# Attention scores of two heads at a time on TensorE row halves, with the work around them moved

**Profile.** One profiled execution on the slowest core, in us unless ns is written; L12 is line 12 of the kernel. 1 busy time (PEld: TensorE's weight loads), 2 busy tenths in 40 slices (PEclk: granted clock), 3 DMA queues, 4 the chain that ended last, 5 costly groups with the idle time before them and its releaser, 6 DMA issues.

```text
span 850.1 us, 14441 instructions; the slowest of 8 cores (845.1 to 850.1 us)
## 1 busy us (share of the span) xinstructions
PE 837.9 (99%) x6220; PEld 676.1 (80%) x6220; DVE 506.7 (60%) x778; ACT 316.9 (37%) x466; POOL 72.0 (8%) x100
## 2 busy tenths in 40 slices
PE   8999999999999999999999999999999999999996
PEld 6777777777777777667667778798789899999995
DVE  5966444434434454755676798634635554586787
ACT  5532112121121212333344458424333341765573
POOL 0800000000000000000002000003537100000000
PEclk9999999999999999999999999999999999999998
DMA  8322122221122222221223323859678679999992
GB/s 259 95 75 75 53 72 75 76 71 62 67 75 75 75 75 75 75 63 62 75 75 126 99 74 105 273 167 268 168 248 257 236 216 316 273 311 310 314 313 107
DMA packets 51103, 125.13 MB, mean 147 GB/s; under 512 B 4379, under 2 KB 22955, under 8 KB 50751
## 3 DMA queue, kind: packets, MB, share of 16 engines
q1 hardware_dynamic: 47808, 112.31, 41.4%
q0 software_dynamic: 2944, 11.19, 5.2%
q10 hardware_dynamic: 288, 0.72, 0.4%
HBM read 119.29 MB, written 4.91 MB: 146 GB/s over the span
## 4 chain that ended last, share of the span: by engine, by line
PE 87%; DVE 7%; ACT 3%; DMA 2%; issue 1%; DVEq 0%; SPq 0%; ACTq 0%
PE ps L669 15%; PE ps L676 14%; PE ps L677 14%; PE ps L999 9%; PE ps L751 6%; PE ps L755 6%; PE ps L756 6%; PE ps L978 2%; DMA w_low_full<-in_w_stream 2%; PE ps L1013 2%; PE ps L942 2%; PE ps L955 1%; PE ps L956 1%; DVE w_low_half L1320 1%; PE ps L989 1%; PE ps L981 1%
## 5 line engine op out<-in xcount | busy, mean ns | idle before, releaser
L676 PE MATMUL ps<-u_half,w_low_half 128*128 128x352 bf16 (+4 forms) x768 | 231.2, 314 | 0.9 <-DVE u_half L1341 0.7
L677 PE MATMUL ps<-u_half,w_low_half 128*128 128x352 bf16 (+4 forms) x736 | 219.9, 312 | 0.0
L1320 DVE TENSOR_TENSOR w_low_half<-w_low_full,w_high 128x1024 bf16<-128x1024 f32 x106 | 134.4, 1271 | 70.1 <-ACT w_high L1070 70.0
L669 PE MATMUL ps<-u,w_high 128*128 128x352 f32 (+4 forms) x768 | 151.4, 338 | 1.0 <-ACT u L1104 1.0
L1070 ACT ACTIVATE w_high<-w_low_full 128x1024 fp32r<-128x1024 f32 x106 | 110.7, 1050 | 59.9 <-DMA w_low_full<-in_w_stream 59.9
L669 PEld LDWEIGHTS ps<-u,w_high 128*128 128x128 f32 x768 | 124.5, 189 | 7.3 <-ACT w_high L1091 1.4
L676 PEld LDWEIGHTS ps<-u_half,w_low_half 128*128 128x128 bf16 x768 | 75.1, 98 | 48.1 <-issue 1.7
L755 PE MATMUL ps<-u_half,w_low_half 128*128 128x352 bf16 x336 | 104.4, 318 | 0.0
L756 PE MATMUL ps<-u_half,w_low_half 128*128 128x352 bf16 x336 | 102.6, 313 | 0.0
L751 PE MATMUL ps<-u,w_high 128*128 128x352 f32 x336 | 101.2, 382 | 0.0
L1148 ACT ACTIVATE act_tmp<-act_tmp 128x704 f32<-128x704 f32 x22 | 17.4, 791 | 217.7 <-DVE act_tmp L1396 211.6
(11 more groups left out here) (386 smaller groups left out, 1176.5 us busy)
## 6 DMA issues: line engine op xcount, KB each, us to landing
w_low_full<-in_w_stream SPq DMA_DIRECT2D x139, 512.0 KB, 4.1
hid_full<-in_w_stream SPq DMA_DIRECT2D x31, 512.0 KB, 9.9
u_full<-in_w_stream SPq DMA_DIRECT2D x18, 512.0 KB, 9.5
x_full<-in_w_stream SPq DMA_DIRECT2D x14, 512.0 KB, 9.0
gates_full<-in_w_stream SPq DMA_DIRECT2D x5, 512.0 KB, 5.0
x_full<-in_x SPq DMA_DIRECT2D x6, 352.0 KB, 8.9
out_k<-hid_full POOLq DMA_DIRECT2D x1, 1284.0 KB, 7.5
w_low_full<-in_w_stream SPq DMA_DIRECT2D x4, 256.0 KB, 8.6
```

The costliest lines, as they stand in the source:

```text
L669: pe.matmul(out, w[0], act[:, k, 0, cols], start=first, stop=False)
L676: pe.matmul(out, w[1], act16[:, k, 1, cols], start=False, stop=False)
L677: return pe.matmul(out, w[2], act16[:, k, 0, cols], start=False, stop=last)
L1320: low = dve.tensor_tensor(tile_low[SLOT[t]], tile_raw[SLOT[t]], tile_high[SLOT[t]].bitcast(F32), ALU.subtract)
```

**Starting point.**

- median of 3 runs: 851.67 us (851.5 to 852.4)
- the profiled execution, its own time: 851.94 us
- its span, slowest core: 850.1 us
- TensorE (PE) busy: 837.9 us, 99% of the span
- VectorE (DVE) busy: 506.7 us, 60%
- ScalarE (ACT) busy: 316.9 us, 37%
- DMA share, GB/s, 602 to 637 us: 0.75, 197
- DMA share, GB/s, 637 to 683 us (PE clock 0.96): 0.73, 232
- DMA share, GB/s, 746 to 806.5 us: 0.99, 312
- PE busy in the last 8.0 us: 1.20 us

**Task.**

```python
def block(x, l, mix_fn):
    x = ffn_half(x, g_ffn1[l], w1_gate[l], w1_up[l], w1_down[l])      # x + 1/2 * SwiGLU(rms(x))
    u = rms_norm(x, g_mix[l])
    qkv, z, qm, gates = split_proj(u, w_in[l])                        # one projection
    a_out, b_out, c_out, states = mix_fn(qkv, z, qm)
    x = x + merge(a_out, b_out, c_out, gates, w_oa[l], w_ob[l], w_oc[l], w_out[l])
    x = ffn_half(x, g_ffn2[l], w2_gate[l], w2_up[l], w2_down[l])
    return x, states

# branch A, for each of 3 dilation groups (window 128/512/2048, dilation 1/4/16), 4 heads of 64:
scores = jnp.einsum('brnqhd,brnkhd->brnhqk', qb, kk) * (1.0 / math.sqrt(dh))
logits = jnp.where(mask, scores + bias, NEG_INF)
lse = jax.nn.logsumexp(logits, axis=-1)
o = jnp.einsum('brnhqk,brnkhd->brnqhd', jnp.exp(logits - lse[..., None]), vv)
# groups of one head slot are weighted by softmax of their lse, which makes one softmax over all keys
```

**Modification.**

- The scores of heads 2c and 2c+1 are made together, one dilation group after each of the jobs s = 10c, 10c+1 and 10c+2: per group a matmul on rows 0 to 63 of TensorE's array for one head and one on rows 64 to 127 for the other, into two banks. VectorE adds the biases group by group; both softmaxes follow; the transposes come after jobs 10c+6 and 10c+8, the weighted sum after job 10c+10.
- GpSimd loads and masks the bias rows group by group, those of heads 2 and 3 together.
- The sample token's transposes move from s = 4 to 7 and its weighted sum from 7 to 9. The two parts of the own tokens' u are made at s = 6 and 7 in place of 7 and 8.
- Seven of the first 16 gates are made in parts in place of six.
- The sums of squares behind the last two RMS norms: in place of one reduction over six features during the last job, running sums of two operands after the jobs before.
- Two more buffers for the tile stream: the first tile's worth of x (from gate tile 11 on) and a part of the gates (from the fifth tile of the second FFN on).

```diff
@@ -207,10 +208,13 @@
 
 
 PACE = 5
-HEAD_SCORES = tuple(PACE * h for h in range(HG))
-HEAD_TURN = tuple(PACE * h + 4 for h in range(HG))
-PAIR_WEIGH = tuple(PACE * h + 6 for h in range(1, HG, 2))
-SELF_SCORES, SELF_TURN, SELF_WEIGH = 1, 4, 7
+PAIR_SCORES = tuple(2 * PACE * c for c in range(HG // 2))
+SCORE_BANKS = ((4, 5), (6, 4), (5, 6))
+HEAD_EXP = tuple(2 * PACE * (h // 2) + 2 + h % 2 for h in range(HG))
+HEAD_NORMAL = tuple(2 * PACE * (h // 2) + 3 + h % 2 for h in range(HG))
+HEAD_TURN = tuple(2 * PACE * (h // 2) + 6 + 2 * (h % 2) for h in range(HG))
+PAIR_WEIGH = tuple(2 * PACE * c + 10 for c in range(HG // 2))
+SELF_SCORES, SELF_TURN, SELF_WEIGH = 1, 7, 9
 MEM_SCORES, MEM_TURN, MEM_WEIGH = 22, 28, 31
 FIRST_PARTS = 2
...
-G_SLOT = RING + 8
-
-SLOT_FROM = (0,) * RING + (T_K + 2, T_OB + 4, T_GU2 + 8, T_GU2 + 9, T_Z + HEAD_SCORES[3] + 6, T_Z + PAIR_WEIGH[1] + 7,
-                           T_Z + 4, T_OB + 5, T_MEMK)
-SLOT_UNTIL = (NT,) * G_SLOT + (T_QM,)
+G_SLOT, B_SLOT, G2_SLOT = RING + 8, RING + 9, RING + 10
+
+SLOT_FROM = (0,) * RING + (T_K + 2, T_OB + 4, T_GU2 + 8, T_GU2 + 9, T_Z + PAIR_SCORES[1] + 8, T_Z + PAIR_WEIGH[1] + 7,
+                           T_Z + 4, T_OB + 5, T_MEMK, T_Z + PAIR_SCORES[1] + 9, T_GU2 + 4)
+SLOT_UNTIL = (NT,) * G_SLOT + (T_QM, NT, NT)
 SLOT_AFTER = {X_SLOT: LATE_FEATURES[-1], M_SLOTS[0]: FILL + MEM_WEIGH, M_SLOTS[1]: FIRST["gate2"] - 1, M_SLOTS[2]: FIRST["gate2"] - 1,
-              K_SLOT: FILL + HEAD_SCORES[3], V_SLOT: FILL + PAIR_WEIGH[1], U_SLOTS[0]: FIRST["z"] - 1,
-              U_SLOTS[1]: FILL + MEM_WEIGH}
+              K_SLOT: FILL + PAIR_SCORES[1] + NG - 1, V_SLOT: FILL + PAIR_WEIGH[1], U_SLOTS[0]: FIRST["z"] - 1,
+              U_SLOTS[1]: FILL + MEM_WEIGH, B_SLOT: FILL + PAIR_SCORES[1] + NG - 1, G2_SLOT: FIRST["out"] - 1}
 
 
 def in_parts(t):
 
     if T_GATE <= t < T_POOL:
-        return (t - T_GATE) % PACE in (2, 3)
+        return t - T_GATE in (2, 3, 4, 12, 13, 14, 15)
     if T_POOL < t < T_OB:
         return (t - T_POOL) % 2 == 1
     return t >= T_DOWN2 or t >= T_GU2 and (t - T_GU2) % 2 == 0
...
@@ -331,7 +335,7 @@
     for j, (job, t) in enumerate(zip(JOBS, fetch)):
         room = None
         if job.kind in ("qm", "gate"):
-            room = 1 if j - FILL > HEAD_TURN[-1] + 1 or (j - FILL) % PACE >= PACE - 2 else 0
+            room = 1 if j - FILL > HEAD_TURN[-1] or (j - FILL) % (2 * PACE) in (6, 7, 9) else 0
...
@@ -536,7 +540,10 @@
         gates_half_flat = gates_half[:, :, :].rearrange("p n t -> p (n t)")
         tile_low.append(gates_half_flat[:, 2 * g_at:2 * g_at + TILE])
         tile_high16.append(gates_half_flat[:, 2 * g_at + TILE:2 * g_at + 2 * TILE])
-        assert g_at + 2 * TILE <= 3 * KD * NOWN and len(tile_raw) == len(SLOT_FROM)
+        tile_raw += [x_flat[:, 0:TILE], tile_raw[G_SLOT]]
+        for views in (tile_high, tile_low, tile_high16):
+            views += [None, views[G_SLOT]]
+        assert g_at + 2 * TILE <= 3 * KD * NOWN and len(tile_raw) == len(SLOT_FROM) and TILE <= KD * NOWN
 
         gates_rounded_flat = gates_rounded[:, :, :].rearrange("p n t -> p (n t)")
 
...
@@ -632,6 +639,10 @@
                 elif n == U_SLOTS[1]:
                     sp.wait_ge(sem("weighed"), HG // 2)
                     sp.wait_ge(sem("m_weighed"), 1)
+                elif n == B_SLOT:
+                    sp.wait_ge(sem("topped"), HG)
+                elif n == G2_SLOT:
+                    sp.wait_ge(job_taken, FIRST["out"])
                 elif n in M_SLOTS:
...
@@ -776,22 +787,27 @@
                                      start=True, stop=True)
                 last.then_inc(sem("v_meaned"), 1)
 
-            def head_scores(h):
-                if h == 0:
+            def pair_scores(c, g):
+
+                if g:
+                    pe.wait_ge(sem("biased"), 2 * NG * c + (1, 3)[g - 1])
+                elif c:
+                    pe.wait_ge(sem("turned_taken"), 6 * c)
+                else:
                     pe.wait_ge(job_taken, FIRST["v"])
                     pe.wait_ge(sem("rooted"), 4)
                     pe.wait_ge(sem("mem_rooted"), 1)
                     pe.wait_ge(sem("v_rooted"), 2)
-                else:
-                    pe.wait_ge(sem("turned_taken"), 3 * h)
-                part = slice(DH * (h % 2), DH * (h % 2) + DH)
-                for g in range(NG):
-                    last = pe.matmul(ps[:, 4 + g, 0:KEYS[g]], q[part, 2 * g + h // 2, 0:P],
-                                     kt[part, h // 2, KT_AT[g]:KT_AT[g] + KEYS[g]], start=True, stop=True)
+                for half in range(2):
+                    part = slice(DH * half, DH * half + DH)
+                    last = pe.matmul(ps[:, SCORE_BANKS[g][half], 0:KEYS[g]], q[part, 2 * g + c, 0:P],
+                                     kt[part, c, KT_AT[g]:KT_AT[g] + KEYS[g]], start=True, stop=True)
                 last.then_inc(sem("scored"), 1)
 
             def head_turn(h):
                 pe.wait_ge(sem("normal"), h + 1)
+                if h % 2:
+                    pe.wait_ge(sem("turned_taken"), 3 * h)
                 for n in range(LG_W // P):
                     last = pe.transpose(ps[:, 4 + n // 4, n % 4 * P:(n % 4 + 1) * P],
                                         logits[:, h % 2, n * P:(n + 1) * P], ident[:, :])
@@ -899,7 +915,7 @@
 
             def own_stat(n, bank):
 
-                pe.wait_ge(sem("summed2"), n + 1)
+                pe.wait_ge(sem("summed2"), OWN_SUMS * (n + 1))
                 pe.matmul(ps[:, bank, 0:NOWN], mean[:, :], ssum[:, n * NOWN:(n + 1) * NOWN], start=True, stop=False)
                 for d in (KD - 2, KD - 1):
                     pe.wait_ge(sem("squared2"), KD * n + d + 1)
...
@@ -1047,8 +1063,9 @@
                     head_turn(HEAD_TURN.index(s))
                 if s in PAIR_WEIGH:
                     pair_weigh(PAIR_WEIGH.index(s))
-                if s in HEAD_SCORES:
-                    head_scores(HEAD_SCORES.index(s))
+                for c in range(HG // 2):
+                    if PAIR_SCORES[c] <= s < PAIR_SCORES[c] + NG:
+                        pair_scores(c, s - PAIR_SCORES[c])
                 if s == SELF_SCORES:
                     self_scores()
                 if s == SELF_TURN:
...
@@ -1256,11 +1273,11 @@
                     act.activation(v_col[0:2, 20:22], ps[0:2, 5, 28:30], ACT.Sqrt, bias=eps[0:2, :]
                                    ).then_inc(sem("v_rooted"), 1)
                 for h in range(HG):
-                    if s == HEAD_SCORES[h] + 1:
+                    if s == HEAD_EXP[h]:
                         head_exp(h)
                     if s == HEAD_TURN[h]:
                         head_copy(h)
-                if s == HEAD_TURN[0] + 3:
+                if s == HEAD_TURN[0]:
                     act.wait_ge(sem("u_own_made"), KD)
                     act.activation(u[:, :, 0, OWN], u_own[:, :, :], ACT.Copy).then_inc(sem("u_own_high"), 1)
                     act.activation(u_own_top[:, :, :], u_own[:, :, :], ACT.Copy).then_inc(sem("u_own_topped"), 1)
...
@@ -1440,16 +1457,22 @@
             splits.until(T_MEMK + 3)
 
 
-            def head_top(h):
-                row, raw = logits[:, h % 2, :], bias[:, h % 2, :]
-                dve.wait_ge(sem("scored"), h + 1)
-                dve.wait_ge(sem("bias_made"), h + 1)
+            def head_biased(h, g):
+
+                row, raw, bank = logits[:, h % 2, :], bias[:, h % 2, :], SCORE_BANKS[g][h % 2]
+                dve.wait_ge(sem("scored"), NG * (h // 2) + g + 1)
+                dve.wait_ge(sem(f"bias_made{h % 2}"), NG * (h // 2) + g + 1)
                 if h >= 2:
                     dve.wait_ge(sem("turned"), 3 * (h - 1))
-                for at, keys, _, g in SEGMENTS:
-                    dve.scalar_tensor_tensor(row[:, at:at + keys], ps[:, 4 + g, at - LG_AT[g]:at - LG_AT[g] + keys], DH ** -0.5,
-                                             raw[:, at:at + keys][:, ::-1], ALU.mult, ALU.add)
-                at = SEGMENTS[0][0] + SEGMENTS[0][1]
+                for at, keys, _, group in SEGMENTS:
+                    if group == g:
+                        last = dve.scalar_tensor_tensor(row[:, at:at + keys], ps[:, bank, at - LG_AT[g]:at - LG_AT[g] + keys],
+                                                        DH ** -0.5, raw[:, at:at + keys][:, ::-1], ALU.mult, ALU.add)
+                last.then_inc(sem("biased"), 1)
+
+            def head_top(h):
+                row, at = logits[:, h % 2, :], SEGMENTS[0][0] + SEGMENTS[0][1]
+                dve.wait_ge(sem("biased"), NG * (h // 2 + 1) * 2)
                 order.then_wait(dve.memset(row[:, at:at + 1], NEG))
                 order.then_wait(dve.tensor_reduce(small[:, 12 + h:13 + h], row, AX_X, ALU.max))
                 dve.tensor_scalar(small[:, 4 + h:5 + h], small[:, 12 + h:13 + h], -1.0, None, ALU.mult
...
@@ -1540,11 +1563,13 @@
                 dve.scalar_tensor_tensor(u2_parts[:, d, 1, :], x_own[:, d, :], g_of(3, d), u2_parts[:, d, 0, :].bitcast(F32),
```

(73 more changed lines are left out.)

**Effect.** The kernel needs nearly the same time, 0.39% more.

| | before | after |
|---|---|---|
| median of 6 runs each | 851.88 us (851.21 to 853.19) | 855.89 us (853.3 to 857.35) |
| ratio, 95% interval | | 1.0039 (1.0025 to 1.0053) |
| spans of the cores, profiled execution | 845.1 to 850.1 us | 844.1 to 853.3 us |

The changed kernel is 0.4% slower. From its page (slowest core, 5): busy us with shares, and rates in 40 equal slices.

The account below looks back on a forecast made before the run. The prediction took TensorE to bound the kernel where the change acts. Savings of 2.3 (scores), 0.4 (seventh gate), 1.2 and 0.8 us (sums of squares) summed to 4.7 us, giving 847.3 us, range 844.8 to 850.8.

Parts of the forecast that it names:

- the change would only shorten work: Attention stage: TensorE is busy throughout, so time is won there only by shorter matmul work; no new wait was counted.
- The scores: Attention stage, scores of four heads: row halves overlap to three steps in place of four, 9.4 us to about 7.1, 2.3 less.
- The seventh gate in parts: Attention stage: one more gate made in parts takes 1.45 us in place of 1.86, 0.4 us less.
- the two terms: Attention stage: 2.3 us saved on the scores and 0.4 us on the seventh gate in parts.
- The sums of squares: Last two RMS norms: dropping the single 1.57 us reduction gives 1.2 us at the very end, 0.8 at the out jobs.
- The step that two more buffers would let fetching start earlier: Weight tile stream: earlier starts need earlier fetching; the attention stage has room and the two buffers use it; no separate size.
- The losing case: Attention stage: VectorE's two softmaxes make TensorE wait at each pair, row halves run serially: about 853.5 us; chance of slower 0.08.
- The clock, for which nothing was counted: Slow stretch after the sample token's thin matmuls, which only move: counted as nothing, though up to 1.7 us may come or go.
- The terms for work: Whole kernel: scores 2.3 us, seventh gate 0.4, sums of squares 1.2 and 0.8, together 4.7 us less.

**Why the prediction was wrong.**

The forecast was 847.3 us, range 844.8 to 850.8, with 0.80 for faster. The kernel took 855.89 us, 0.4% slower.

**The main cause.** The step that failed is that the change would only shorten work, with no new wait of TensorE in the attention stage; the sum had no term for one. The change lets the second and the fourth head's transposes wait for ScalarE's copies of the head before, two jobs after its transposes, and makes ScalarE split a weight tile (round it, as part of a gate in parts) in front of those copies two jobs sooner than before, while the tile lands later (5.2 to 12.2 us after its issue, 3.3 to 5.8 before). On the slowest core ScalarE stood 9.24 us in the split of a tile that had not landed, and TensorE idled 4.25 us behind it, and again 3.3 us at the fourth head. The first of these stalls is on three cores of eight, the second on all (0.9 to 3.3 us). In the attention stretch, from the first scores to the first branch product, TensorE idled 4.7 us on an average core (2.9 to 8.8), where it had never idled before. With the copies put ahead of the split, the kernel went from 1.0039 to 0.9981 of the kernel before: that order alone is worth 0.6%, more than the whole measured loss. With the order left as it was and the splits made two jobs later, as before, the waits went as well, and the kernel took 0.9987. The Trainium skill, page "TensorE: Matmul & The Clock Gate", section "Architectural detail: the array is 16× 32×32, not 1× 128×128", says that ScalarE works its queue strictly in order; the trace agrees, the copies begin at 634.48 us, behind the split that began at 633.51 us, though the transposes that they copy had been done since 627.8 us.

**The scores: right in kind, too small in size.** The prediction held that only two of the four instructions of a group overlap, three steps for four, which takes 9.4 us to 7.1. Measured: 5.5 us, 3.9 us saved in place of 2.3, so more than one pair overlaps. The Trainium skill, page "TensorEngine Tiling (Array Packing)", section "Key Properties", says that tiles of the array work in parallel; the trace agrees, with 0.84 us for four instructions of 384 columns on two halves, where one head alone took 2.34 us for four of 384 and two of 512.

**The seventh gate in parts: too large.** Forecast 0.4 us. Worked out from all gates of the stretch, on a core of each kernel whose clock did not fall, a gate in parts takes about 1.6 us and a job in f32 1.8 us, so 0.2 us. All work of the attention stretch (its length less idle time and clock loss) fell by 3.5 us on average; the two terms had 2.7. The transposes and the pool products, 0.2 and 0.3 us longer on these two cores, took back a part of what the scores gave.

**The sums of squares: nearly right.** Forecast 1.2 us at the very end and 0.8 at the out jobs, 2.0 in all. Measured, from the first branch product to the end: 148.4 us before, 146.9 after, 1.5 us. Of this, 0.8 to 1.1 us by core lies between the first gate of the second FFN and the last product of its last job, where the wait of 1.02 us became 0.39. From that product to the end it was 8.3 to 8.9 us on the four cores on which TensorE had waited for the reduction, and 7.3 to 7.4 on the other four; now it is 7.3 to 7.4 us on all. So the forecast 1.2 us came on the slowest core and nothing on half of the cores. No run had the running sums alone; these are readings of the two traces.

**The step that two more buffers would let fetching start earlier: wrong in the attention stage.** Taking the new one in x, and the old one in the keys three tiles sooner, put two waits at the head of the fetch queue on the slowest core, 8.0 us until attention was done with the keys and 4.5 us until it was done with x. The DMA share between 645 and 660 us fell from 0.83 to 0.22, and the next tile to be split was issued late. Without these two placements the kernel took 1.0001 of the time before in place of 1.0039; which of the two weighs more was not run. The prediction counted only what a buffer may give, not that the queue serves tiles in order and stops at the first buffer that isn't free. The second new buffer, in the gates, was not tried alone.

**The losing case: named for the wrong engine.** It put the wait on VectorE's two softmaxes at each pair, with the row halves running one after the other. The halves overlapped. VectorE did cost 0.8 to 2.2 us at the first head's transposes on five cores, nothing at the second pair, and through something that the prediction did not have: GpSimd's masks, now beside the normalization, stretched it from 0.89 to as much as 5.79 us. With the masks behind the normalizations none took over 0.98 us and no core waited for VectorE there, yet the kernel still took 1.0043, as the stalls behind ScalarE grew; so this was not the main cause. The Trainium skill, page "SBUF — State Buffer", section "🔬 SBUF: two separate sides", says that VectorE, in a mode that uses two ports, and GpSimd share a pair of ports under an exclusive lock for a whole instruction; the trace agrees, on core 1 the stretched instruction ends at 627.10 us, 0.96 us after the last of GpSimd's eight masks at 626.14.

**The clock, for which nothing was counted: 1.1 us too few.** Time lost at 1.2 GHz in the attention stretch (half of the time at that clock) went from 1.5 to 2.6 us. Before, seven cores lost 1.7 us each, about 30 us after the first scores, with TensorE busy throughout. After, cores 0 and 5 lost 1.7 us more, right behind the stall at the fourth head, and cores 2 and 4, which had the stall at the second head, 3.4 us more; core 7 lost nothing. On core 5 the ten transposes behind the first stall took 2.37 us, as they came into the low clock, in place of 1.25.

The terms for work, 4.7 us, measured 5.0 (3.5 + 1.5). What failed is that nothing was charged for waits: 4.7 us of idle and 1.1 of clock on an average core, and 8.8 and 1.7 (3.4 less 1.7) on the worst, which is the one that counts.

**What stays open.** With the copies first, no buffer in x and the one in the keys taken as late as before, the kernel took 0.9974 of the time before, 2.5 us less, not the 5.0 that the work alone would give. Idle was still 1.7 us and clock loss 2.4. The two repairs do not add up: alone they are worth 0.6% and 0.4%, together 0.65%. What is left is a wait for the sample token's copies, which stand behind the same split (0.6 to 2.3 us on four cores), and small waits for VectorE at the first transposes and at the pool and memory products; making the split itself later removed the first and gave 2.2 to 2.5 us of wait at the pool products. No run was free of all of them. The bias rows of two heads at once do delay the tile (up to 12.2 us to landing, 3.1 to 4.0 with the rows left out), but leaving them out made no version clearly faster, as GpSimd's masks then fell onto VectorE's normalization on every core. So how much of the loss is the late tile and how much the early split is not told apart.

**What to carry to other kernels.**

On a bound engine at 99%, shorter work shows only if every queue that feeds it still has its slack: list, for each new wait, what stands before its release in the releasing engine's queue, and when the operand of that item lands, on the slowest core. Here the order of two items on ScalarE, an engine 37% busy, was worth 0.6%, more than halving the scores. A new buffer may be placed in an in-order fetch stream only for a tile whose turn comes after the buffer is free; a tile placed there too soon holds up all behind it.

**What was not expected of the hardware.**

- Two instructions on row halves overlap better than three steps for four: 0.84 us for four of 384 columns, where a head alone took 2.34 us for four of 384 and two of 512.
- A VectorE tensor_scalar of 128x1280 f32 takes 0.89 us alone and up to 5.79 us while GpSimd adds f32 tensors.
- The same kernel's cores differ by 8 us in the attention stretch (92.5 to 100.5) once transfers stand on the path; before, by 1.7 us. The transfer of the same 512 KB tile took 5.2 us on one core and 12.2 us on another.
- The lower granted clock cost 1.7 us of the attention stretch on seven of eight cores before, with no idle time of TensorE there, and up to 5.1 us with the stalls.
